# Modulation groups of a host summed in one PSUM bank, X loaded in four transfers, first FFN's products partly placed among the last modulation groups

### What is the reference?

```python
# block 1, per layer: 9 modulation vectors of 1024 from silu(c) @ ada_w + ada_b (one set for x, one for ctx)
def ffn_step(t, sh, sc, g, wi, wo):
    return t + 0.5 * g * swiglu(modulate(rms(t), sh, sc), wi, wo)
x = ffn_step(x, sh1, sc1, g1, pre_wi, pre_wo)
o_l, o_c = mixer(h_lat=modulate(rms(x), sh2, sc2), h_ctx=modulate(rms(xc), ch2, cc2))
x = x + g2 * o_l
x = ffn_step(x, sh3, sc3, g3, post_wi, post_wo)
...
# block 2 ends with PEER: 8 heads, the 16 best of 128 keys on each side, the 16 best of 16 x 16 pairs
v1, i1 = lax.top_k(s1, 16); v2, i2 = lax.top_k(s2, 16)
top_s, pos = lax.top_k(v1[..., :, None] + v2[..., None, :], 16)
w = gelu(x @ u[expert]) * softmax(top_s);  y = w @ v[expert]
```

### What was edited?

The groups of one host are summed in one bank: group number `row` of a host places its two vectors at rows `2*row` and `2*row+1` of each strip, by multiplying with a window of `cs` that is zero elsewhere. A host has one copy, one turn and one store at its end; the four starting groups have two. The PE's hosting steps of the FFNs are unrolled, and `wi1` hosts from its second step on instead of its first. X is loaded in four transfers. The FFN's first three tiles take H's chunks 0 to 3 between the starting groups, and the loads behind the starting groups wait for them to land. In the routing, the low parts of 21 of the 44 tiles go from GpSimd to VectorE, between its own steps, and the Gelu table is loaded right behind the Exp.

```diff
+START_BATCHES = 2
+BATCH = {host: START_BATCHES + n for n, (host, _) in enumerate(ADA_HOST)}
+SIDE_AT = {"wi0": 0, "wi1": 1}
+C_AT = 2 * (BATCH_MAX - 1)
+POOL_LOWS = (range(0, 13), range(17, 27))
...
-            sp.dma_start(X[:, :, :, :], x_in).then_inc(x_loaded, 16)
+            for n in range(KC // 2):
+                sp.dma_start(X[:, :, 2 * n:2 * n + 2, :], x_in[:, :, 2 * n:2 * n + 2, :]).then_inc(x_loaded[n], 16)
...
+            sp.wait_ge(ada_in[len(ADA_ORDER) - 1], 16 * ADA_TILES)
             load_tile("wi0", AHEAD)
...
+            gelu_table()
             with act.Fori(0, (ROUTE_CHUNKS - EXP_CHUNKS) // R) as i:
...
+            def batch_out(host):
+                if host[:2] == "wi":
+                    act.wait_ge(side_used, side_used_before(int(host[2:]) + 1))
                 else:
+                    act.wait_ge(tile_used, ada_first(HOSTED[host][-1]) + ADA_TILES)
+                nc.scalar.activation(batch_rows(host), STRIPS[host][:, :], ACT.Copy).then_inc(rows_ready, 1)
...
+            own_lows = [n for n in range(ROUTE_CHUNKS) if not any(n in steps for steps in POOL_LOWS)]
+            def route_low(n):
+                t = RING["peer"] + AHEAD + n
+                if n == 0 or n - 1 not in own_lows:
+                    dve.wait_ge(lo_ready, split_at(t))
+                split(t)
...
+                    if h % 4 == 3:
+                        route_low(own_lows[2 * t + h // 4])
...
+                    for n in own_lows[4 + 4 * (2 * t + a):][:2]:
+                        route_low(n)
                     link(nc.vector.tensor_tensor(
                         match[:, :, :, :],
...
+                    for n in own_lows[4 + 4 * (2 * t + a) + 2:][:2]:
+                        route_low(n)
...
+            for n in own_lows[20:]:
+                route_low(n)
...
-            low_parts(RING["peer"], ROUTE_CHUNKS, range(R))
+            for steps in POOL_LOWS:
+                low_parts(steps)
...
+            def strips(to, n, tile, row, first):
                 for k in range(2):
                     at = STRIP * ((2 * n + k) % 4)
-                    ins = nc.tensor.matmul(to[at:at + STRIP, :], cs[:, 2 * n + k, :], tile[:, k * 512:(k + 1) * 512],
-                                           start=n < 2, stop=n >= 2, skip_group_check=True)
+                    ins = nc.tensor.matmul(to[at:at + STRIP, :], cs[:, 2 * n + k, C_AT - 2 * row:C_AT - 2 * row + STRIP],
+                                           tile[:, k * 512:(k + 1) * 512], start=first and n < 2, stop=n >= 2, skip_group_check=True)
...
+            def turn(to, rows, n):
                 for j in range(4):
-                    ins = nc.tensor.matmul(to[:, 2 * j:2 * j + 2], rows[:, j * P:(j + 1) * P], strip_sum[:, :],
+                    ins = nc.tensor.matmul(to[:, 2 * n * j:2 * n * (j + 1)], rows[:, j * P:(j + 1) * P], selector(n),
                                            start=True, stop=True)
...
-                    g = ada_after(pair, u, 2)
-                    if g is not None:
-                        if pair == "pair_b" and u - LAG > per:
-                            pe.wait_ge(of(pair, "ol_ready"), (u - LAG) // per)
-                        ada_turn(g)
+                    if batch_after(pair, u, 2):
+                        batch_turn(pair)
...
-            for n in range(len(ADA_ORDER)):
-                start_product(n)
-                if n % 2 == 1:
-                    ada_turn(n - 1)
-                    ada_turn(n)
+            start_product(0)
+            start_product(1)
+            start_turn(0)
+            first_chunks(range(0, 2))
+            start_product(2)
+            first_chunks(range(2, 3))
+            start_product(3)
+            first_chunks(range(3, 4))
+            start_turn(1)
```

More of the change, by code:

```diff
@@ L100, in hosted_groups @@
     assert at == sum(ADA_PART)
+    assert all(n <= BATCH_MAX for _, n in ADA_HOST)
     return got
@@ L206, in program @@
         small = sb("small", [P, N_SMALL], scratch + 22 * KB)
[L207 to L211, removed]
+        mod = sb("mod", [P, 2, ADA_CHUNKS, 2], scratch + 24 * KB + 64)
+        tiny = sb("tiny", [P, 64], scratch + 25 * KB + 192)
+        strip_sum = sb("strip_sum", [P, C_AT + 2], scratch + 22 * KB + 2016)
+        cs = sb("cs", [P, KC, C_AT + STRIP], scratch + 25 * KB + 448)
+        mem = sb("mem", [P, KC, NT], scratch + 27 * KB + 128)
         G = sb("G", [P, P, NT], gates_at)
@@ L231, in program @@
         in_loaded = sem("in_loaded")
-        x_loaded = sem("x_loaded")
+        x_loaded = [sem(f"x_loaded{n}") for n in range(KC // 2)]
         rows_ready = sem("rows_ready")
@@ L448, in ada_group, with batch_after @@
             return groups[u // 2] if 0 <= u < 2 * len(groups) else None
-        def ada_after(pair, u, k):
-            return ada_group(pair, u - k) if (u - k) % 2 == 1 else None
+        def batch_after(pair, u, k):
+            return pair in HOSTED and u - k == 2 * len(HOSTED[pair]) - 1
         def after_ada(pair):
@@ L467, in ada_first, with batch_rows, selector, modulation @@
             return RING[pair] + ADA_TILES * (g - HOSTED[pair][0])
[L469 to L479, removed]
+        STRIPS = {"wi0": bank[4], "pair_a": bank[5], "wi1": bank[4], "pair_b": bank[7]}
+        def batch_rows(host):
+            return stage_z[:, 0, :] if host[:2] == "wi" else ada_rows[:, :]
+        def selector(n):
+            return strip_sum[:, 0:2 * n]
+        def modulation(g, n):
+            at = SMALL["ada_b"][0] + 4 * g
+            to = mod[:, :, :, :].rearrange("p l j v -> p (l j) v")[:, 4 * g:4 * (g + n), :]
+            return (to.rearrange("p (n j) v -> p n j v", j=4),
+                    small[:, at:at + 4 * n].rearrange("p (n j) -> p n j", j=4))
         def hosts(f):
@@ L487, in side_used_before, with wi_steps @@
             return ADA_TILES * sum(hosts(n) for n in range(f))
[L489 to L493, removed]
+        def wi_steps(engine, f, step, unrolled=False):
+            n, last, lead = hosts(f), FC // 2, SIDE_AT.get(f"wi{f}", 0)
+            for i in range(lead):
+                step(i, None, False)
+            step(lead, 0 if n else None, False)
+            if n > 1 and unrolled:
+                for i in range(1, n):
+                    step(i + lead, i, False)
+            elif n > 1:
                 with engine.Fori(1, n) as i:
-                    step(i, True, True)
+                    step(i + lead, i, False)
+            rest = lead + 1
             if n:
-                step(n, False, True)
-            rest = n + 1 if n else 1
+                step(n + lead, None, True)
+                rest = n + lead + 1
             if rest < last:
                 with engine.Fori(rest, last) as i:
-                    step(i, False, False)
+                    step(i, None, False)
         def value_bank(pair, p):
@@ L567, in load_wi @@
                 for s in range(R):
-                    if side and s % 2 == 0:
-                        load_side(f, i - 1, s // 2)
+                    if side is not None and s % 2 == 0:
+                        load_side(f, side, s // 2)
                     load_tile(f"wi{f}", s, i)
-            sp.dma_start(X[:, :, :, :], x_in).then_inc(x_loaded, 16)
+            for n in range(KC // 2):
+                sp.dma_start(X[:, :, 2 * n:2 * n + 2, :], x_in[:, :, 2 * n:2 * n + 2, :]).then_inc(x_loaded[n], 16)
             for n, g in enumerate(ADA_ORDER):
@@ L585, in _ @@
                 if f is not None:
-                    side = hosts(f)
-                    if f:
-                        load_wi(f, 0, False)
+                    side, lead = hosts(f), SIDE_AT.get(f"wi{f}", 0)
+                    for i in range(0 if f else 1, 1 + lead):
+                        load_wi(f, i, None)
+                    rest = 1 + lead
                     if side:
[L590 to L595, removed]
+                        load_wi(f, rest, 0)
+                        with sp.Fori(1, side) as i:
+                            load_wi(f, i + 1 + lead, i)
+                        rest += side
+                    if rest < n:
+                        with sp.Fori(rest, n) as i:
+                            load_wi(f, i, None)
                 else:
@@ L765, in chunks @@
                 def chunks(i, side, done):
+                    if done:
+                        batch_out(f"wi{f}")
                     for jj in range(2):
@@ L772, in chunks @@
                         split(t + 1 + AHEAD, i, 4)
-                        if side and jj == 1:
-                            side_evac(f, i)
                         act.wait_ge(a_ready, FC * f + 2 * i + jj + 1)
@@ L915, in first_half, with first_split, other_splits @@
             def first_half():
[L916 to L919, removed]
+                start_out(0)
                 act.wait_ge(mod_ready, 1)
+            def first_split():
+                split(RING["wi0"])
+            def other_splits():
+                split(RING["wi0"] + 1)
```

(141 more changed lines are left out.)

44 lines of the change are left out of this document (16 added, 28 removed).

### What did one profiled run look like?

How to read it: one execution, slowest core, us unless ns; L and a number is a source line. 1 busy time by engine, 2 the same in 40 slices (tenths; PEclk the granted TensorE clock), 3 DMA queues, 4 the chain that set the end, 5 groups by cost and what they waited for, 6 DMA issues and landing times.

```text
span 2997.8 us, 47265 instructions
## 1 busy us (share of the span) xinstructions
PE 2844.3 (95%) x16500; PEld 2381.9 (79%) x16500; DVE 1692.1 (56%) x2909; ACT 1229.5 (41%) x1986; POOL 245.6 (8%) x163
## 2 busy tenths in 40 slices
PE   7999999997999999999998889997899999999999
PEld 4777886753878888888885489995898999888888
DVE  3333348766533334433348465586589777677765
ACT  4322234255322223322234454456445455445444
POOL 2000013200100001000011000000068100000000
PEclk9999999998999999999999999999999999999999
DMA  7444232262152232322323445551466555677764
GB/s 272 169 168 168 99 99 71 78 243 88 37 197 96 98 101 90 105 98 93 105 97 119 163 153 181 195 189 48 141 201 195 171 173 172 199 241 240 243 202 141
DMA packets 144845, 445.09 MB, mean 148 GB/s; under 512 B 16088, under 2 KB 44888, under 8 KB 144224
## 3 DMA queue, kind: packets, MB, share of 16 engines
q1 hardware_dynamic: 112896, 409.51, 40.7%
q10 hardware_dynamic: 31840, 34.13, 3.2%
HBM read 428.37 MB, written 15.20 MB: 148 GB/s over the span
## 4 chain that ended last, share of the span: by engine, by line
PE 82%; DVE 10%; ACT 3%; DMA 2%; issue 1%; SPq 1%; POOL 0%; ACTq 0%; DVEq 0%
PE bank L1759 20%; PE bank L1761 20%; PE bank L1760 20%; PE bank L2213 12%; PE bank L1775 2%; PE bank L2185 2%; PE bank L2036 1%; DVE w_lo L1111 1%; ACT w_hi L629 1%; PE bank L2077 1%; DMA raw<-w_stream_dram 1%; PE bank L1782 1%; PE bank L2048 1%; DVE cand L1544 1%; PE bank L2068 1%
## 5 line engine op out<-in xcount | busy, mean ns | idle before, releaser
L1759 PE MATMUL bank<-H,w_hi 128*128 128x256 f32 (+1 forms) x3344 | 1110.3, 332 | 28.3 <-DVE H L1144 11.6
L1111 DVE TENSOR_TENSOR w_lo<-raw,w_hi 128x1024 fp32r<-128x1024 f32 x584 | 714.8, 1225 | 657.5 <-ACT w_hi L629 652.2
L1761 PE MATMUL bank<-H,w_lo 128*128 128x256 f32 (+1 forms) x3344 | 1082.7, 324 | 0.0
L1760 PE MATMUL bank<-H,w_hi 128*128 128x256 f32 (+1 forms) x3344 | 1082.6, 324 | 0.0
L629 ACT ACTIVATE w_hi<-raw 128x1024 fp32r<-128x1024 f32 x628 | 660.0, 1052 | 224.5 <-PE bank L1761 175.3
L1759 PEld LDWEIGHTS bank<-H,w_hi 128*128 128x128 f32 x3344 | 641.5, 192 | 115.7 <-issue 47.9
L1760 PEld LDWEIGHTS bank<-H,w_hi 128*128 128x128 f32 x3344 | 641.5, 192 | 53.2 <-issue 4.9
L1761 PEld LDWEIGHTS bank<-H,w_lo 128*128 128x128 f32 x3344 | 640.7, 192 | 49.9
L1759 PE MATMUL bank<-act_hi,w_hi 128*128 128x512 f32 (+1 forms) x770 | 267.4, 347 | 0.0
L1761 PE MATMUL bank<-act_hi,w_lo 128*128 128x512 f32 (+1 forms) x770 | 266.9, 347 | 0.0
L1760 PE MATMUL bank<-act_lo,w_hi 128*128 128x512 f32 (+1 forms) x770 | 266.9, 347 | 0.0
(11 more groups left out here) (225 smaller groups left out, 2762.4 us busy)
## 6 DMA issues: line engine op xcount, KB each, us to landing
raw<-w_stream_dram SPq DMA_DIRECT2D x704, 512.0 KB, 3.3
ada_side<-w_stream_dram SPq DMA_DIRECT2D x52, 512.0 KB, 3.7
gelu_scratch<-gelu ACTq DMA_DIRECT2D x108, 128.0 KB, 3.5
gelu_in<-gelu_scratch ACTq DMA_DIRECT2D x108, 128.0 KB, 3.4
ada_start<-w_stream_dram SPq DMA_DIRECT2D x16, 512.0 KB, 13.7
bias<-bias_in_dram ACTq DMA_DIRECT2D x1, 3072.0 KB
X<-x_in_dram SPq DMA_DIRECT2D x1, 2048.0 KB, 10.3
mem<-mem_in_dram SPq DMA_DIRECT2D x1, 1024.0 KB, 16.9
```

The costliest lines, as they stand in the source:

```text
L1111: nc.vector.tensor_tensor(w_lo[:, s, :], raw[:, s, :], w_hi[:, s, :].bitcast(F32), ALU.subtract).then_inc(lo_ready, 1)
L1759: nc.tensor.matmul(to, w_hi[:, s, cut], hi, start=first, stop=False, skip_group_check=True)
L1760: nc.tensor.matmul(to, w_hi[:, s, cut], lo, start=False, stop=False, skip_group_check=True)
L1761: return nc.tensor.matmul(to, w_lo[:, s, cut], hi, start=False, stop=last, skip_group_check=True)
```

### What were the times without the change?

| what | value |
|---|---|
| median of 3 runs | 3002.62 us |
| profiled execution: its own time, its span | 2999.55 us, 2997.8 us |
| PE busy | 2844.3 us (95%) |
| DVE, ACT, POOL busy | 1692.1, 1229.5, 245.6 us |
| PE on the chain of work that ended last | 82% (DVE 10%, ACT 3%, DMA 2%) |
| 0 to 40 us: PE busy, DMA share | 21.67 us, 0.90 |
| 60 to 180 us (first FFN): PE busy | 120.00 us |
| 600 to 715 us (first attention): PE, DVE busy | 103.19, 80.75 us |
| 1640 to 1725 us (second attention): PE, DVE busy | 68.93, 39.61 us |
| 2320 to 2340 us (end of the routing): PE busy | 13.23 us |

### What did the forecast say?

The prediction took PE (TensorE), 95% busy, to bound the kernel almost everywhere. Its terms 11 + 6 + 12 + 5 + 4.5 + 6 gave 44.5 us less, so 2958 us, range 2943 to 2976 us.

### Did it help?

Faster: a run takes 1.3% less time than it did.

The changed kernel takes 2967.51 us (median), beside 3003.11 us for the kernel before on the same chip: a ratio of 0.9874, 95% interval 0.985 to 0.9898. (One of four executions was a slow one of 7123.41 us and is left out of the ratio.) The profiled execution took 2967.14 us, its span is 2965.3 us: 32.5 us less than the 2997.8 us before.

What follows compares the result with a forecast made beforehand.

Steps and rivals of the forecast that it cites:

- Second attention, forecast -12: In pair_b 8 turns become 1 and their 13.8 us waits for VectorE's store go: 12 of some 21 us counted.
- some of that returns as other waits: In pair_b, part of the 13.8 us waited for VectorE's store comes back elsewhere, so 12 of some 21 us.
- Start, forecast -4.5: At the start, FFN products moved into PE's gaps save 8.3 us, of which 4.5 us remain after chunks 4 to 7.
- half of the FFN's first products could move into TensorE's gaps: At the start, half of the products' 16.6 us can run before 40.13 us; 4.5 of these 8.3 us remain.
- the last groups land when they land: At the start, the last starting group lands at 36.46 us whatever is done with X.
- First attention, forecast -6: In pair_a 11 turns become 1; PE also waits for VectorE's probabilities there, so 6 of 10 us counted.
- VectorE as the second limit: In pair_a PE also waits for VectorE's probabilities, so only 6 of 10 us were counted.
- -11 for eleven turns: In wi0 and wi1 PE never rests and 13 turns of about 1 us become 2: 11 us less.
- -5 for the side tiles: wi1's 5.3 us wait for its first side tiles goes, as they are asked for a step earlier: 5 us.
- Routing, forecast -6: In the routing, PE loses waits for GpSimd's low parts and part of the 6.0 us for the gates: 6 us.
- let VectorE's chain end level: In the routing, VectorE's 26 us of added low parts are about offset by faster steps while GpSimd rests.
- about 13 us on each of the first two: In the routing, VectorE's 256-element sums and 2048-element products each regain about 13 us with GpSimd resting.

### Why was the prediction right in its time and wrong in its parts?

The forecast was 2958 us, a gain of 44.5 us; measured were 2967.5 us and 35.6 us. The main cause of the gain is the second attention: 22.0 of the 32.5 us between the traces. There, each of eight groups had a turn on TensorE (eight small matmuls that make columns of the group's sums), and in front of six of them stood a wait of 2.3 us for VectorE's store of the values just formed (the store itself takes 0.42 us, but stands behind VectorE's softmax work). One turn at the end replaced them. With turns and wait both put back the stage took 100.2 us, at a granted clock of 0.87 (97.0 before at 0.91, 75.0 after at 0.96); with the wait alone 85.6 us; with the turns alone 75.4 us.

- **Second attention, forecast -12, measured -22.0 us.** The mechanism was named (the turn and the wait in front of it); its size was off. The step that failed was "some of that returns as other waits": it took 9 us off a gain of 21 us, but of 13.8 us of waiting only 3.0 returned. What the sum left out is how the parts act together: turns alone cost 0.4 us of stage (2.1 us against a run with an undisturbed opening of the stage), the wait alone 10.6, both 25.2 us. By the period from one group to the next: 8.4 us with neither, 8.8 with the turn, 10.4 with the wait, 11.4 with both. And with both, most periods took 13.0 us, because matmuls ran at TensorE's half level (1.2 GHz) behind the wait and the turn; that happened four times in the kernel before, where the stretch from 1651 to 1658 us was granted 0.76, and five times with both put back.
- **Start, forecast -4.5, measured +6.1 us.** The forecast said that half of the FFN's first products could move into TensorE's gaps, and that the last groups land when they land. The second part held (31.3 and 36.3 us). The first missed that TensorE works in order: the products of chunks 0 and 1 of H, the FFN's input, stood ahead of the third group. They waited 4.4 and 1.3 us for low parts of weight tiles, which VectorE makes and each product needs, then ran 0.43 us apart instead of 0.23, at a granted clock of 0.50 behind the pause. So the third group was taken at 40.5 us and the second turn came at 48.7 us, and chunks 4 to 7, which need that turn, came later than before. With both turns ahead of the products the memory's squares start at 57.8 instead of 62.7 us, and the kernel took 2959.9 us. So the placing cost 4.9 us. The four transfers of X, whose sums are ready 4 us earlier, brought nothing on a path that the groups' landing sets: even so ordered, the start is 1.2 us longer than before.
- **First attention, forecast -6, measured +1.4 us.** TensorE's busy time fell from 97.2 to 91.2 us and the stage did not shorten; in four more kernels with the same code there it took 114.9 to 116.0 us, against 114.7 before. The forecast took VectorE as the second limit; it is the transfers of the groups' tiles, for which the waits rose from 3.3 to 10.6 us. With half of each tile loaded the waits were 1.7 us and the stage 105.8 us.
- **FFNs, forecast -11 for eleven turns and -5 for the side tiles, measured -11.2 us in all.** The side tiles' wait of 5.3 us went. The turns were mis-sized: in the first FFN, from the first to the last group's product, 226.7 us became 220.0 with nine turns fewer inside, 0.75 us a turn and not 1. The 0.95 us of a row of eight small matmuls overlap the work on both sides. The loop around them was unrolled by the same change, and no run separates the two.
- **Routing, forecast -6, measured -7.0 us.** The size held, but not the step that was to give it. The forecast let VectorE's chain end level and TensorE lose waits of its own. But TensorE's last wait there is for the gates, at the end of VectorE's chain (6.0 us before, 5.5 after), so with a chain as long as before nothing would have been gained. The chain became 7.0 us shorter, 133.9 instead of 141.0 us, and that is the gain. It took in 21 low parts, about 26 us, and 3.3 us of waiting for their high parts, and got back 17.4 us on the 16 sums, 12.6 us on the eight products and comparisons and 3.4 us on the gates, which GpSimd had slowed (by its busy time, 10.3 us less in all); the forecast had put about 13 us on each of the first two and nothing on the gates. With all low parts on GpSimd again the stretch took 286.8 us, against 286.9 before, though the Gelu table was still loaded early.

In the routing the rows can be read together with a page. The Trainium skill, page "SBUF — State Buffer", section "Who interferes with whom", says that a VectorE instruction with two inputs in SBUF contends with a GpSimd instruction that reads SBUF, that one with at most one SBUF input, outside the modes that use both port pairs, does not, and that the shared ports are an exclusive lock. The traces agree: the sums and comparisons with two inputs fell from 1.52 to 0.42 us and from 3.88 to 2.28 us, while MAX8 (0.28 us) and the 2048-element reduction (2.29 and 2.28 us), with one input, stayed. The slowest sum took 2.63 us beside GpSimd, its own 0.41 us and nearly one low part of GpSimd (2.41 us).

That the time fell within the range is in part luck, because errors of both signs met: 10.6 us too much hoped for at the start, 7.4 us in the first attention and 4.8 us in the FFNs stand against 10 us in the second attention and 1 us in the routing.

### What carries over to other kernels?

Price a wait and the work behind it together and by the stage: the same turn cost at most 0.4 us of a period where it filled a pause, 0.75 us in a stream without pauses, 1.0 us behind a wait, and 2.6 us where slow matmuls followed. Work moved ahead on an engine that runs in order must be ready when its turn comes, or it holds back what stands behind it; look at what the moved work itself waits for. Before counting work taken from the busiest engine as gain, look for the transfer that lands just in time behind it, and for the wait that ends last: only what shortens that one's chain counts.

### What did the runs show of the hardware?

Pauses of 2.3 us were enough to go with a lower clock of TensorE: with a turn behind each, the second attention's mean granted clock was 0.87 and 0.91, with single matmul groups at half pace; with the pauses alone it was 0.95, and slow matmuls came behind the last of six only; with the turns alone it was 0.98. Why the turn, which is itself work, makes the difference stays open. In the kernel after, with neither, it was 0.96, as one wait of 0.88 us for a tile near the stage's opening had slow matmuls behind it.

Where runs have the same code they still spread by some us. In six kernels with the change the stretch from the end of the first attention to the second took 888.9 to 894.6 us, against 900.1 in the one trace of before: a gain of 5.5 to 11.2 us, of which -5.6 us in the table is the low end. The start, with the same order of work, ended at 62.6 to 66.1 us in five kernels. The first FFN's stretch was steadier, 548.7 to 550.6 us in six. The terms of the table are known no better than that.
